# Where the four weight slots of a two-layer encoder kernel begin in SBUF

### What is the reference?

```python
def reference(x, ...):
    for layer in range(2):
        h = rmsnorm(x, mix_norm[layer])
        if layer % 2 == 0:
            z = h @ e_w_in[i]                 # 1024 x 2304
            ...                               # short conv, sliding-window attention
            y = concat(rmsnorm(ya), rmsnorm(yb)) @ e_w_out[i]   # 1024 x 1024
        else:
            z = h @ o_w_in[i]                 # 1024 x 1696
            ...                               # spatial gating, latent attention
            y = concat(rmsnorm(yc), rmsnorm(yd)) @ o_w_out[i]   # 1024 x 1024
        x = x + y
        h = rmsnorm(x, ffn_norm[layer])
        gate, up = split(h @ w_ffn_in[layer])          # 1024 x 5632
        x = x + (silu(gate) * up) @ w_ffn_out[layer]   # 2816 x 1024
    return x
```

### Which lines change?

Each half of each of the four slots becomes a tensor of its own. The halves of one slot lie 4096 bytes apart, and both begin at the same distance past a multiple of 512 bytes: 16, 32, 128 and 256 bytes for the four slots. All buffers allocated after the slots up to the next rounding to 1024 bytes move by 512 bytes; what lies behind that rounding keeps its place. Instructions, their number, their sizes and their waits stay the same; only addresses change.

```diff
+PHASE = (16, 32, 128, 256)
...
-    w_hi = sb("w_hi", [P, W_SLOTS, 1024], F32R)
-    w_lo = sb("w_lo", [P, W_SLOTS, 1024], F32R)
+    w_at = place[0]
+    w_hi = [at("w_hi_" + "abcd"[i], [P, 1028], F32R, w_at + 8192 * i + PHASE[i] // 32 * 32) for i in range(W_SLOTS)]
+    w_lo = [at("w_lo_" + "abcd"[i], [P, 1028], F32R, w_at + 8192 * i + 4096 + PHASE[i] // 32 * 32) for i in range(W_SLOTS)]
+    place[0] = w_at + 8192 * W_SLOTS + 512
+    w_hi = [t[:, PHASE[i] % 32 // 4:PHASE[i] % 32 // 4 + 1024] for i, t in enumerate(w_hi)]
+    w_lo = [t[:, PHASE[i] % 32 // 4:PHASE[i] % 32 // 4 + 1024] for i, t in enumerate(w_lo)]
...
-            hi_, lo_ = w_hi[:, n % W_SLOTS, :], w_lo[:, n % W_SLOTS, :]
+            hi_, lo_ = w_hi[n % W_SLOTS][:, :], w_lo[n % W_SLOTS][:, :]
```

More of the change, by code:

```diff
@@ L694, in hi @@
                 act.wait_ge(uq_columns, O_UQ.index(n) + 1)
-            pairs = list(zip(ordered(n, w_hi[:, s, :], None), ordered(n, None, raw[:, n % 2, :])))
+            pairs = list(zip(ordered(n, w_hi[s][:, :], None), ordered(n, None, raw[:, n % 2, :])))
             for dst, src in pairs:
@@ L700, in high_slice @@
         def high_slice(n, k):
-            return act.activation(ordered(n, w_hi[:, n % W_SLOTS, :], None)[k], ordered(n, None, raw[:, n % 2, :])[k],
+            return act.activation(ordered(n, w_hi[n % W_SLOTS][:, :], None)[k], ordered(n, None, raw[:, n % 2, :])[k],
                                   ACT.Copy)
@@ L1118, in lo @@
             dve.wait_ge(hi_done, n + 1 + shift)
-            parts = zip(ordered(n, w_lo[:, s, :], None), ordered(n, None, raw[:, n % 2, :]),
-                        ordered(n, w_hi[:, s, :].bitcast(F32), None))
+            parts = zip(ordered(n, w_lo[s][:, :], None), ordered(n, None, raw[:, n % 2, :]),
+                        ordered(n, w_hi[s][:, :].bitcast(F32), None))
             for dst, src, high in parts:
@@ L1126, in low_slice @@
             s = n % W_SLOTS
-            return TT(ordered(n, w_lo[:, s, :], None)[k], ordered(n, None, raw[:, n % 2, :])[k],
-                      ordered(n, w_hi[:, s, :].bitcast(F32), None)[k], ALU.subtract)
+            return TT(ordered(n, w_lo[s][:, :], None)[k], ordered(n, None, raw[:, n % 2, :])[k],
+                      ordered(n, w_hi[s][:, :].bitcast(F32), None)[k], ALU.subtract)
         def through(p):
@@ L1762, in first_load @@
         def first_load():
+            weights_high, weights_low = w_hi[E_Q % W_SLOTS], w_lo[E_Q % W_SLOTS]
             def pass_of(kk, left, right, start, stop):
@@ L1766, in pass_of @@
                     c = slice(512 * kk + P * t, 512 * kk + P * t + P)
-                    ins = MM(ps[:, t, :], left[:, E_Q % W_SLOTS, c], right[:, kk, :], start=start, stop=stop)
+                    ins = MM(ps[:, t, :], left[:, c], right[:, kk, :], start=start, stop=stop)
                 return ins
@@ L1771, in first_load @@
             pe.wait_ge(first_high, 1)
-            pass_of(0, w_hi, h_hi, True, False)
+            pass_of(0, weights_high, h_hi, True, False)
             pe.wait_ge(h_lo_ready, 1)
-            pass_of(0, w_hi, h_lo, False, False)
+            pass_of(0, weights_high, h_lo, False, False)
             pe.wait_ge(first_low, 1)
-            pass_of(0, w_lo, h_hi, False, False)
+            pass_of(0, weights_low, h_hi, False, False)
             turn_x(1)
@@ L1779, in first_load @@
             pe.wait_ge(hi_done, E_Q + 1)
-            pass_of(1, w_hi, h_hi, False, False)
+            pass_of(1, weights_high, h_hi, False, False)
             pe.wait_ge(h_lo_ready, 2)
-            pass_of(1, w_hi, h_lo, False, False)
+            pass_of(1, weights_high, h_lo, False, False)
             ready(E_Q)
-            pass_of(1, w_lo, h_hi, False, False).then_inc(load_used, 1)
+            pass_of(1, weights_low, h_hi, False, False).then_inc(load_used, 1)
         warm_up(3)
@@ L1978, in ffn_out @@
                     ready(m + j, 4 * i)
-                    wh, wl = w_hi[:, (m + j) % W_SLOTS, :], w_lo[:, (m + j) % W_SLOTS, :]
+                    wh, wl = w_hi[(m + j) % W_SLOTS][:, :], w_lo[(m + j) % W_SLOTS][:, :]
                     for kk in range(2):
@@ L2048, in _ @@
                     ins = product(ps[:, t, :], h_hi[:, 2 * j + kk, t * P:(t + 1) * P], h_lo[:, 2 * j + kk, t * P:(t + 1) * P],
-                                  w_hi[:, n % W_SLOTS, c], w_lo[:, n % W_SLOTS, c], j == 0 and kk == 0, j == 3 and kk == 1)
+                                  w_hi[n % W_SLOTS][:, c], w_lo[n % W_SLOTS][:, c], j == 0 and kk == 0, j == 3 and kk == 1)
             ins.then_inc(load_used, 1)
@@ L2102, in key_tiles @@
             pe.wait_ge(oq_turned, 6 + 2 * half)
-            keys = lambda w, kk, j: w[:, n % W_SLOTS, 512 * kk + P * j:512 * kk + P * j + P]
+            keys = lambda w, kk, j: w[n % W_SLOTS][:, 512 * kk + P * j:512 * kk + P * j + P]
             for kk in range(2):
@@ L2111, in value_tiles @@
             n = O_UKV + half
-            values = lambda w, kk: w[:, n % W_SLOTS, 512 * kk + 256:512 * kk + 512]
+            values = lambda w, kk: w[n % W_SLOTS][:, 512 * kk + 256:512 * kk + 512]
             for t in (2 * part, 2 * part + 1):
@@ L2236, in slices @@
             def slices(n, j, tiles):
-                wh, wl = w_hi[:, n % W_SLOTS, :], w_lo[:, n % W_SLOTS, :]
+                wh, wl = w_hi[n % W_SLOTS][:, :], w_lo[n % W_SLOTS][:, :]
                 for kk, t in tiles:
```

### What did one profiled run look like?

The page is one execution under the profiler, slowest core; times in us unless marked ns, Lnnn a source line. Parts: engine busy times, 40 slices in busy tenths (PEclk is TensorE's granted clock), DMA queues, the critical chain, the costliest instruction groups (busy, mean ns, idle before and its releaser), DMA issues. The chain is left out here.

```text
span 1112.0 us, 13661 instructions
## 1 busy us (share of the span) xinstructions
PE 1102.9 (99%) x5105; PEld 887.1 (80%) x5105; DVE 560.2 (50%) x784; ACT 420.4 (38%) x662; POOL 102.9 (9%) x126
## 2 busy tenths in 40 slices
PE   8999999999999999999999999999999999999998
PEld 7777788888888888888877766788888888888887
DVE  6678977434433433242466588656433433453321
ACT  5545445333322322231345567544322322332110
POOL 6000000001000100000002023000000100110000
PEclk9999999999999999999999999999999999999999
DMA  7422223333333233322233200223233333327431
GB/s 236 159 57 76 76 75 96 114 95 95 94 94 94 94 102 103 98 95 85 67 103 94 77 35 1 77 96 112 89 101 94 94 97 100 102 78 170 113 123 48
DMA packets 101289, 106.00 MB, mean 95 GB/s; under 512 B 26235, under 2 KB 77888, under 8 KB 101120
## 3 DMA queue, kind: packets, MB, share of 16 engines
q1 hardware_dynamic: 83536, 103.04, 29.8%
q10 hardware_dynamic: 16656, 2.10, 1.1%
q0 software_dynamic: 1056, 0.30, 0.1%
HBM read 101.23 MB, written 2.10 MB: 93 GB/s over the span
## 5 line engine op out<-in xcount | busy, mean ns | idle before, releaser
L1122 DVE TENSOR_TENSOR w_lo<-raw,w_hi 128x1024 fp32r<-128x1024 f32 (+2 forms) x192 | 224.6, 1176 | 419.1 <-ACT w_hi L697 416.3
L697 ACT ACTIVATE w_hi<-raw 128x1024 fp32r<-128x1024 f32 (+2 forms) x192 | 194.2, 1017 | 468.7 <-PE ps L1685 438.4
L1683 PE MATMUL ps<-h_hi,w_hi 128*128 128x512 f32 x912 | 359.7, 394 | 1.0 <-DVE h_lo L1146 1.0
L1685 PE MATMUL ps<-h_hi,w_lo 128*128 128x512 f32 x912 | 355.1, 389 | 0.0
L1684 PE MATMUL ps<-h_lo,w_hi 128*128 128x512 f32 x912 | 355.0, 389 | 0.0
L1683 PEld LDWEIGHTS ps<-h_hi,w_hi 128*128 128x128 f32 x912 | 171.3, 188 | 42.9 <-issue 6.7
L1684 PEld LDWEIGHTS ps<-h_lo,w_hi 128*128 128x128 f32 x912 | 171.2, 188 | 36.7 <-issue 1.7
L1685 PEld LDWEIGHTS ps<-h_hi,w_lo 128*128 128x128 f32 x912 | 171.2, 188 | 35.9
L581 POOL TENSOR_TENSOR ffn_t<-ffn_t,row_scale 128x512 f32<-128x512 f32 x40 | 51.0, 1295 | 614.2 <-ACT ffn_t L883 614.2
L1684 PE MATMUL ps<-w_lo,act_hi 128*128 128x512 f32 (+1 forms) x178 | 68.8, 387 | 0.0
L1685 PE MATMUL ps<-w_hi,act_lo 128*128 128x512 f32 (+1 forms) x178 | 68.8, 387 | 0.0
(11 more groups left out here) (283 smaller groups left out, 1173.4 us busy)
## 6 DMA issues: line engine op xcount, KB each, us to landing
raw<-in_w_ffn_in SPq DMA_DIRECT2D x88, 512.0 KB, 3.5
raw<-in_w_ffn_out SPq DMA_DIRECT2D x44, 512.0 KB, 3.7
raw<-in_e_w_in SPq DMA_DIRECT2D x17, 512.0 KB, 3.7
raw<-in_o_w_in SPq DMA_DIRECT2D x8, 512.0 KB, 3.6
raw<-in_o_w_out SPq DMA_DIRECT2D x8, 512.0 KB, 3.6
raw<-in_e_w_out SPq DMA_DIRECT2D x8, 256.0 KB, 3.9
raw<-in_e_w_out SPq DMA_DIRECT2D x4, 512.0 KB, 4.5
out_tok<-x_blocks ACTq DMA_DIRECT2D x16, 128.0 KB, 2.5
```

The lines of the kernel that those rows point to most:

```text
L697: ins = act.activation(dst, src, ACT.Copy)
L1122: ins = TT(dst, src, high, ALU.subtract)
L1683: MM(dst, st_hi, mv_hi, start=start, stop=False)
L1685: return MM(dst, st_lo, mv_hi, start=False, stop=stop)
```

### How long did it take before?

| what | value |
|---|---|
| time, median of 2 runs | 1114.61 us (1114.23 to 1114.98) |
| span of the profiled execution | 1112.0 us |
| PE busy | 1102.9 us (99%), 5105 matmuls |
| weight loads of PE (PEld) | 887.1 us (80%) |
| VectorE busy | 560.2 us (50%) |
| ScalarE busy | 420.4 us (38%) |
| DMA moved | 106.00 MB, mean 95 GB/s |

### What happened to the run time?

The kernel now needs 1.2% more time.

The changed kernel takes 1127.98 us (median of 2 runs, 1127.36 to 1128.60) against 1114.61 us before: a ratio of 1.0119, with a 95% interval of 1.009 to 1.0149. It is slower by 13.4 us.

The account below looks back on a forecast made before the run. The prediction took the stream of matrix products on PE to bound the kernel. With 0 added and 0 removed it expected 1114.6 us again, and predicted 1114.5 us, 8 times in 10 between 1103 and 1124.

Parts of the forecast that it names:

- the stream of matmuls bounds the kernel: Whole kernel: PE is busy for 1102.9 of 1112.0 us, so only the distance between two matmuls can move the time.
- the longest wait: PE over the whole span: its longest wait of all was given as 2.5 us.
- no engine that writes the slots would matter: DVE and ACT, busy half the span or less, write slots about a whole slot ahead; slightly slower writing would not show.
- added: 0: Whole kernel: no instruction, byte or wait is added and only start addresses move, so the change costs 0.
- the spare 13.4 ns: Each matmul step, above 213.3 ns for 512 columns: 32 cycles, read as a fixed cost of changing weights.
- the rival that promised 15 to 58 us: Weight reads collide with moving reads; other starts give back 58 us, or 15 to 29; over 2% faster had 0.11.
- a longer load would hide behind the stream: Weight loads of 188 ns end some 38 ns before their matmul, so a few ns more stay hidden.
- A cost in the slot at 16 bytes: Slot at 16 bytes: 22 ns for a quarter of the matmuls, 1138 us in all; over 2% slower had 0.11.
- The time of 1114.5 us: Whole kernel: the predicted time, with 0.78 for a result within 2%.
- the range that ended at 1124: Whole kernel: 8 times in 10 the time was to lie between 1103 and 1124 us.

### Why was the prediction wrong?

The main cause, as measured: TensorE needs longer from matmul to matmul when the stationary tile that is being loaded and the moving operand that streams meanwhile begin at certain distances from each other. A slot at 32 bytes against activations at 0 adds 6.2 ns to each of 947 steps (5.9 us), one at 128 bytes adds 5.1 ns to each of 935 (4.8 us), and the matmuls in which a slot moves add 2.7 us in all. That is 13.4 of the 13.5 us by which the span grew. With the slots at 32 and 128 bytes alone put back to 0 the kernel took 1115.76 us against 1114.39; with all four at 32 it took 1141.17; with the whole of SBUF moved by 32 bytes, activations and slots alike, it took 1114.81 and no slot's steps were longer, in either role. So at 32 bytes it is the distance between the two operands that counts, not the slot's own start; the other distances were tried with the activations at 0 alone.

Point by point:

- That the stream of matmuls bounds the kernel, and that only the distance between two starts can move the time, was right. PE is busy for 99% of the span before and after, and all of the loss is in that distance. The 2.5 us that it called the longest wait are four waits together, of 1.0 us at most; the longest single one is 1.9 us, before and after, so the argument holds.
- That no engine that writes the slots would matter was right. The recorded time of VectorE and ScalarE did not change (560.2 and 560.0 us, 420.4 and 420.5 us), and with every buffer moved by 32 bytes, so that all of their writes were off too, nothing was slower. The prediction had the slots written about a whole slot ahead; in the feed-forward stages a low half is done 12 to 14 us before its first use, over two loads of 24 matmuls.
- The step that failed is the term "added: 0", and behind it the reading of the spare 13.4 ns; the term measured 13.5 us. Before the change each step lasted 226.7 ns where 512 columns, one in each cycle of the granted 2.4 GHz, would pass in 213.3 ns. The prediction saw that this was the same whichever operand came from a slot, and took it for a fixed cost that no address could move. But in the kernel before, every tile of a slot began at a multiple of 512 bytes and the activations that met it began at one too. A cost that depends on their distance could not have shown itself there: an even figure in a trace with a single alignment says nothing of other alignments. The 13.4 ns themselves stayed in every run; no distance tried got below 226.7 ns, so the rival that promised 15 to 58 us by avoiding a collision is not borne out either. What the 13.4 ns are, no run shows.
- That a longer load would hide behind the stream was a wrong question. The loads did not grow longer (a median of 188 ns in both traces), and the step did all the same: after the last matmul with a tile of the slot at 16 bytes, under which a tile of the slot at 32 bytes was being loaded, the next one started 235 ns later instead of 227.
- A cost in the slot at 16 bytes was priced at 22 ns for a quarter of the matmuls, 1138 us in all, from the 188 ns load and the 213 ns stream. No run shows such a price: that slot adds 0.25 ns per stationary load, and those at 32 and 128 bytes add 6.2 and 5.1. A tile at 256 bytes reaches across a multiple of 512 bytes as those at 32 and 128 do, and adds 0.06 ns; reaching across one is not what costs.
- The time of 1114.5 us was 13.5 us short, and 1127.98 us lies above the range that ended at 1124.

In the Trainium skill, "TensorE: Matmul & The Clock Gate", Part 2, "Step-by-step: what each phase is for", TensorE has two independent SBUF read ports, and loading the next tile's weights "doesn't steal SBUF read bandwidth from the running matmul". The traces here do not bear that out for all addresses, if the reads are what meets: a step with a load under it grew by up to 14 ns (241 against 227) with nothing but start addresses changed. With the stationary tile at distance 256 the growth is 0.06 ns.

What stays open: that the two reads collide in the memory is the plain reading, since the cost appears with the load, during the stream, and at 32 bytes goes away when both operands move together; but no run took the overlap away, moved the activations alone or moved everything by another distance, and the traces do not show the reads. Why 8 bytes cost 3.7 ns and 16 bytes 0.25, what makes the patterns repeat every 2, 3, 5 or 7 matmuls, and what carries a growth of 23 to 25 ns over the first five steps of the slot that moves after the one at 128 bytes, is not explained.

### What carries over to other kernels?

Where matmul follows matmul without a wait, let stationary tiles and moving operands begin at the same distance past a multiple of 256 bytes; a buffer allocated at an odd place between them can cost 2.4% of a kernel like this (1141.17 against 1114.39 us with slots 32 bytes off). Moving all buffers together by 32 bytes cost nothing (1114.81 us). To see it in a profile, measure from start to start of equal matmuls and group by buffer: no longer wait, no longer load and no lower clock showed it here.

### What did the runs show of the hardware that was not expected?

- A step of 226.7 ns between fp32r matmuls of 512 columns, with both operands at multiples of 512 bytes, grew by 6.2 ns on average with the stationary tile 32 bytes further on, and by 5.1 ns with 128 bytes; 256 bytes left it as it was (0.06 ns more).
- The growth repeats from load to load: gaps of 232 and 235 ns in turn at 32 bytes, and a pattern of seven with one gap of 241 ns at 128 and at 384 bytes, the same in the feed-forward input and output products with the slot as stationary operand.
- Where the slot moves and the activations are stationary, 16 bytes cost 3 to 4 ns per matmul, though next to nothing (0.2 to 0.25 ns) the other way round.
